# Modulation columns from stationary weight units, in one block with the first projection

### What is the reference?

```python
silu_c, silu_cc = jax.nn.silu(c), jax.nn.silu(c_ctx)
for i in range(DEPTH):
    mod_l = (silu_c @ mod_w[i] + mod_b[i]).reshape(B, 1, N_MOD, D_MODEL)      # mod_w[i]: 1024 x 6144
    mod_c = (silu_cc @ mod_w[i] + mod_b[i]).reshape(1, N_MOD, D_MODEL)
    sh1, sc1, gt1, sh2, sc2, gt2 = [mod_l[:, :, s] for s in range(N_MOD)]
    ...
    u_l = rmsnorm(lat, norm_g[i, 0]) * (1 + sc1) + sh1
    u_c = rmsnorm(cx, norm_g[i, 0]) * (1 + csc1) + csh1
    ...            # layer 0: the mixer's first projection, u @ m_w_in (gates, q, k, v, o)
```

### What was edited?

Four things change in the opening and in `mlstm_in`. (1) In units 0, 2 and 3 the weights become stationary, in blocks of 128 x 128, and the two condition columns move: 32 products of two columns for each unit, which yield columns at once, so the copy of a row and the small products that turned it fall away. The sums of a unit lie in four banks of PSUM, and the addition of the bias becomes two operations. (2) The two halves of a unit have semaphores of their own, and each is waited for apart. (3) Opening and `mlstm_in` become one block, without the barrier between them; semaphores take its place. (4) The gate products follow each chunk of the scaled tokens, as does the split on ScalarE. All token transposes now come behind all unit products on TensorE, as most did before. The diff, with lines that only moved to another indent left out:

```diff
-BY_ROW, BY_VECTOR = (0, 2, 3), 1
-BANK_ORDER = (0, 1, 5, 6, 7, 2, 3, 4)
+BY_TURN, BY_VECTOR = (0, 2, 3), 1
+BANK_ORDER = (0, 1, 2, 3, 5, 6, 7, 4)
...
-def opening(k):
+def opening(k, block):
...
-    first_in = [k.sem(f"first_in{n}") for n in range(FIRST)]
+    first_in = [[k.sem(f"first_in{n}_{h}") for h in range(2)] for n in range(FIRST)]
...
-    with nc.Block() as block:
...
-                    sp.dma_start(staged[n][:, 4 * h:4 * h + 4, :], source).then_inc(first_in[n], 16)
+                sp.dma_start(staged[n][:, 4 * h:4 * h + 4, :], source).then_inc(first_in[n][h], 16)
...  (ScalarE)
-            def copy_row(n):
-                act.wait_ge(row_ready, n + 1)
-                if n >= 2:
-                    act.wait_ge(cols_ready, 1)
-                nc.scalar.activation(rows[0:2, n % 2, :], k.ps[0:2, 2 + n % 2, :], ACT.Copy).then_inc(row_copied, 1)
-
-            copy_row(0)
...
-            for n in range(1, len(BY_ROW)):
-                copy_row(n)
...  (TensorE)
-            def turn_row(n):
-                pe.wait_ge(row_copied, n + 1)
-                for c in range(4):
-                    at = (4 * BY_ROW[n] + c) * 2
-                    last = nc.tensor.matmul(k.ps[:, 4, at:at + 2], rows[0:2, n % 2, c * P:(c + 1) * P], k.ident[0:2, 0:2],
-                                            start=True, stop=True)
+        def products(unit):
+
+            for c in range(KD):
+                if c % 4 == 0:
+                    pe.wait_ge(first_in[unit][c // 4], 16)
+                for b in range(4):
+                    last = nc.tensor.matmul(k.ps[:, 4 + b, 2 * unit:2 * unit + 2], staged[unit][:, c, b * P:(b + 1) * P], k.c_cols[:, c, :],
+                                            start=(c == 0), stop=(c == KD - 1))
             last.then_inc(cols_ready, 1)
...
-            for n, unit in enumerate(BY_ROW):
-                if n >= 2:
+        for n, unit in enumerate(BY_TURN):
+            if n == 2:
                     sum_vector()
-                    pe.wait_ge(row_copied, n - 1)
-                pe.wait_ge(first_in[unit], 32)
-                for c in range(KD):
-                    last = nc.tensor.matmul(k.ps[0:2, 2 + n % 2, :], k.c_cols[:, c, :], staged[unit][:, c, :],
-                                            start=(c == 0), stop=(c == KD - 1))
-                    if c == 3 and n:
-                        turn_row(n - 1)
-                last.then_inc(row_ready, 1)
+            products(unit)
...
-            for c in BANK_ORDER[:5]:
-                turn_tokens(c)
-            turn_row(len(BY_ROW) - 1)
-            for c in BANK_ORDER[5:]:
-                if c == 4:
-                    pe.wait_ge(cols_added, 1)
+        for c in BANK_ORDER:
+            if c >= 4:
+                pe.wait_ge(cols_added, 2)
             turn_tokens(c)
...  (VectorE)
-            dve.wait_ge(first_in[BY_VECTOR], 32)
             for c in range(KD):
+            if c % 4 == 0:
+                dve.wait_ge(first_in[BY_VECTOR][c // 4], 16)
...
+    def raw_ready(engine, c):
+        n = BANK_ORDER.index(c)
+        engine.wait_ge(raw_by_act if n % 2 else raw_by_dve, 2 * (n // 2 + 1))
+
+    return raw_ready, cols_ready, tok_turned
...
-    def split_u_high(self, act):
+    def split_u_high(self, act, raw_ready=None):
         for c in range(KD):
+            if raw_ready:
+                raw_ready(act, c)
             self.nc.scalar.activation(self.k.u_high[:, c, :], self.u_raw[:, c, :], ACT.Copy).then_inc(self.u_high_done, 1)
...
-def mlstm_in(k):
+def mlstm_in(k, block, raw_ready, first_cols_ready, tok_turned):
...
-    with nc.Block() as block:
...
             bg.load_gain(sp, 0)
+        sp.wait_ge(first_cols_ready, FIRST)
             for i in range(2):
                 bg.load(sp, i)
...
-            for c in range(KD):
-                last = nc.tensor.matmul(k.ps[0:32, 0, :], w_gate[:, c, :], k.u_raw[:, c, :], start=(c == 0), stop=(c == KD - 1))
+        for n, c in enumerate(BANK_ORDER):
+            raw_ready(pe, c)
+            last = nc.tensor.matmul(k.ps[0:32, BANK_ORDER[0], :], w_gate[:, c, :], k.u_raw[:, c, :], start=(n == 0), stop=(n == KD - 1))
...
-            w.split_u_high(act)
+        act.wait_ge(tok_turned, KD)
+        w.split_u_high(act, raw_ready)
...
+        def opening_and_mlstm_in():
+
+            with nc.Block() as block:
+                mlstm_in(k, block, *opening(k, block))
+
         order = [
-            lambda: opening(k),
-            lambda: mlstm_in(k),
+            opening_and_mlstm_in,
```

More of the change, by code:

```diff
@@ L368, in opening @@
     own, lb_ready, c_ready, cols_kept = k.sem("setup_chain"), k.sem("lb_ready"), k.sem("c_ready"), k.sem("cols_kept")
-    first_in = [k.sem(f"first_in{n}") for n in range(FIRST)]
-    row_ready, row_copied, cols_ready, scaled = (k.sem("first_" + n) for n in ("row_ready", "row_copied", "cols_ready", "scaled"))
+    first_in = [[k.sem(f"first_in{n}_{h}") for h in range(2)] for n in range(FIRST)]
+    cols_ready, scaled = (k.sem("first_" + n) for n in ("cols_ready", "scaled"))
+    raw_by_dve, raw_by_act = k.sem("first_raw_by_dve"), k.sem("first_raw_by_act")
     cols_added, vector_added = k.sem("first_cols_added"), k.sem("first_vector_added")
@@ new lines, in _, with unit @@
+    @block.sync
+    def _(sp):
+        def unit(n):
+            for h in range(2):
+                source = a["mod_w"][0, h * HALF:(h + 1) * HALF, n * HALF:(n + 1) * HALF].rearrange("(k p) n -> p k n", p=P)
+                sp.dma_start(staged[n][:, 4 * h:4 * h + 4, :], source).then_inc(first_in[n][h], 16)
+        sp.dma_start(k.crows[0:8, :], a["c_ctx"].rearrange("(k p) -> k p", p=P)).then_inc(c_in, 16)
+        sp.dma_start(k.crows[8:16, :], a["c"][0].rearrange("(k p) -> k p", p=P)).then_inc(c_in, 16)
+        unit(0)
+        unit(1)
+        unit(2)
+        sp.dma_start(k.resid[:, 0:2, :], a["ctx"][0].rearrange("(t p) d -> p t d", p=P)).then_inc(k.x_in, 16)
+        sp.dma_start(k.resid[:, 2:4, :], a["x"][0].rearrange("(t p) d -> p t d", p=P)).then_inc(k.x_in, 16)
+        unit(3)
+        k.stream.send(sp, RING)
+        sp.wait_ge(small_in, 96)
@@ new lines, in _ @@
+    @block.gpsimd
+    def _(pool):
+        pool.memset(k.ones[:, :], 1.0).then_inc(made, 1)
+        pool.wait_ge(made, 1)
+        pool.affine_select(out=k.ident[:, :], in_=k.ones[:, :], compare_op=ALU.is_equal, fill=0.0, base=0,
+                           pattern=[[-1, P]], channel_multiplier=1).then_inc(made, 1)
+        pool.affine_select(out=k.before[:, :], in_=k.ones[:, :], compare_op=ALU.is_gt, fill=0.0, base=0,
+                           pattern=[[1, P]], channel_multiplier=-1).then_inc(made, 1)
+        pool.affine_select(out=k.after[:, :], in_=k.ones[:, :], compare_op=ALU.is_gt, fill=0.0, base=0,
+                           pattern=[[-1, P]], channel_multiplier=1).then_inc(made, 1)
+        pool.iota(iota_i[:, 0:384], pattern=[[1, 384]], base=0, channel_multiplier=0).then_inc(iota_made, 1)
+        pool.iota(iota_i[:, 384:400], pattern=[[0, 2], [1, 8]], base=8, channel_multiplier=0).then_inc(iota_made, 1)
+        for i in range(8):
+            size, n = 2 ** i, P // 2 ** i
+            view = same[:, i, :].rearrange("p (b l) -> p b l", l=size)
+            pool.affine_select(out=view, in_=k.ones[:, :].rearrange("p (b l) -> p b l", l=size),
+                               compare_op=ALU.is_ge, fill=0.0, base=0, pattern=[[-size, n], [0, size]],
+                               channel_multiplier=1).then_inc(same_made, 1)
+            pool.wait_ge(same_made, 2 * i + 1)
+            pool.affine_select(out=view, in_=view, compare_op=ALU.is_ge, fill=0.0, base=size - 1,
+                               pattern=[[size, n], [0, size]], channel_multiplier=-1).then_inc(same_made, 1)
+        pool.memset(k.bias_zero, 0.0).then_inc(k.bg.cleared, 1)
@@ new lines, in _ @@
+    @block.scalar
+    def _(act):
+        act.dma_start(k.crows[16:32, :], a["h_lb_raw"][0].rearrange("a (k p) -> (a k) p", p=P)).then_inc(rows_in, 16)
+        act.dma_start(k.vrows[0:64, :], a["norm_g"].rearrange("l n (k p) -> (l n k) p", p=P)).then_inc(rows_in, 16)
+        act.dma_start(k.vrows[64:88, :], a["m_w_conv"][0].rearrange("t (k p) -> (t k) p", p=P)).then_inc(rows_in, 16)
+        act.dma_start(k.vrows[88:96, :], a["m_g_head"][0].rearrange("(k p) -> k p", p=P)).then_inc(rows_in, 16)
+        act.dma_start(k.vrows[96:104, :], a["h_g_head"][0].rearrange("(k p) -> k p", p=P)).then_inc(rows_in, 16)
+        act.dma_start(k.vrows[104:120, :], a["h_b_f"][0].rearrange("a (k p) -> (a k) p", p=P)).then_inc(rows_in, 16)
+        act.dma_start(k.brows[0:2 * KD, :], a["mod_b"][0, 0:2 * D].rearrange("(m p) -> m p", p=P)).then_inc(rows_in, 16)
+        act.wait_ge(c_in, 32)
+        nc.scalar.activation(k.crows[0:16, :], k.crows[0:16, :], ACT.Silu).then_inc(silu_done, 1)
+        for g in range(4):
+            act.dma_start(k.gate_bias[(g // 2) * 8:(g // 2) * 8 + 8, g % 2:g % 2 + 1],
```

(321 more changed lines are left out.)

340 lines of the change are left out of this document (removed).

### What does the profiler show before the change?

The page is one execution under the profiler, slowest core; times in us unless marked ns, Lnnn a source line. Parts: engine busy times, 40 slices in busy tenths (PEclk is TensorE's granted clock), DMA queues, the critical chain, the costliest instruction groups (busy, mean ns, idle before and its releaser), DMA issues. The chain is left out here.

```text
span 1905.5 us, 23744 instructions
## 1 busy us (share of the span) xinstructions
PE 1791.9 (94%) x8836; PEld 1474.9 (77%) x8836; DVE 1364.5 (72%) x1445; ACT 1025.8 (54%) x1237; POOL 133.6 (7%) x138
## 2 busy tenths in 40 slices
PE   7999897899999998899997869999999999999997
PEld 2688676787887877688886758888888888888886
DVE  4676368755554556577449558998989898989898
ACT  2643343532222124422344447888888787878775
POOL 2251120000000000100003020000000000000002
PEclk9999898899999999899999969999999999999999
DMA  7544601544443552344220339999999999999996
GB/s 270 177 145 142 243 1 56 165 134 145 162 140 105 184 188 104 111 166 155 89 89 1 139 126 337 357 404 355 404 352 405 348 408 348 408 350 408 353 407 224
DMA packets 147368, 433.87 MB, mean 228 GB/s; under 512 B 8106, under 2 KB 30802, under 8 KB 147165
## 3 DMA queue, kind: packets, MB, share of 16 engines
q1 hardware_dynamic: 144792, 428.56, 61.0%
q0 software_dynamic: 1152, 4.19, 0.6%
q10 hardware_dynamic: 1350, 0.11, 0.1%
HBM read 416.59 MB, written 16.25 MB: 227 GB/s over the span
## 5 line engine op out<-in xcount | busy, mean ns | idle before, releaser
L2843 DVE TENSOR_TENSOR w_low<-e_ring,w_high 128x1536 fp32r<-128x1536 f32 x383 | 610.9, 1620 | 84.8 <-ACT w_high L2747 83.9
L2747 ACT ACTIVATE w_high<-e_ring 128x1536 fp32r<-128x1536 f32 (+1 forms) x381 | 520.2, 1380 | 157.3 <-PE ps L2665 131.6
L2663 PE MATMUL ps<-w_high,list_h 128*128 128x512 f32 (+1 forms) x768 | 290.3, 378 | 4.2 <-DVE list_l L2861 4.2
L2664 PE MATMUL ps<-w_low,list_h 128*128 128x512 f32 (+1 forms) x768 | 286.6, 373 | 0.0
L2665 PE MATMUL ps<-w_high,list_l 128*128 128x512 f32 (+1 forms) x768 | 286.6, 373 | 0.0
L1724 ACT ACTIVATE fw_high<-ring 128x1024 fp32r<-128x1024 f32 x62 | 65.7, 1060 | 262.2 <-PE ps L1653 190.3
L1775 DVE TENSOR_TENSOR fw_low<-ring,fw_high 128x1024 fp32r<-128x1024 f32 x62 | 76.0, 1225 | 149.5 <-ACT fw_high L1724 149.5
L2663 PEld LDWEIGHTS ps<-w_high,list_h 128*128 128x128 f32 x768 | 144.7, 188 | 25.5 <-issue 4.4
L2665 PEld LDWEIGHTS ps<-w_high,list_l 128*128 128x128 f32 x768 | 144.5, 188 | 21.1
L2664 PEld LDWEIGHTS ps<-w_low,list_h 128*128 128x128 f32 x768 | 144.8, 189 | 20.7
L1651 PE MATMUL ps<-u_high,fw_high 128*128 128x512 f32 x352 | 140.9, 400 | 7.5 <-DVE fw_low L1775 7.5
(11 more groups left out here) (442 smaller groups left out, 3331.9 us busy)
## 6 DMA issues: line engine op xcount, KB each, us to landing
e_ring<-in_e_w_gu_dram SPq DMA_DIRECT2D x96, 1536.0 KB, 8.9
e_ring<-in_e_w_down_dram SPq DMA_DIRECT2D x48, 1536.0 KB, 8.7
bg_area<-in_mod_w_dram SPq DMA_DIRECT2D x72, 512.0 KB, 4.1
e_ring<-in_e_w_gu_dram SPq DMA_DIRECT2D x32, 1024.0 KB, 7.6
ring<-in_f_w_gu_dram SPq DMA_DIRECT2D x22, 1024.0 KB, 7.8
ring<-in_h_w_in_dram SPq DMA_DIRECT2D x10, 2048.0 KB, 8.0
e_ring<-in_e_w_down_dram SPq DMA_DIRECT2D x16, 1024.0 KB, 7.1
ring<-in_m_w_in_dram SPq DMA_DIRECT2D x6, 2048.0 KB, 9.3
```

The costliest lines, as they stand in the source:

```text
L2663: nc.tensor.matmul(out, high[:, f, :], w_high[:, c, :], start=(f == 0), stop=False)
L2664: nc.tensor.matmul(out, high[:, f, :], w_low[:, c, :], start=False, stop=False)
L2747: nc.scalar.activation(piece(k.w_high, p), raw_piece(k, p), ACT.Copy).then_inc(S.high_done, 1)
L2843: nc.vector.tensor_tensor(piece(k.w_low, p), raw_piece(k, p), piece(k.w_high, p).bitcast(F32), ALU.subtract).then_inc(S.low_done, 1)
```

### What were the times without the change?

| | us |
|---|---|
| median of 3 runs | 1909.59 (1908.63 to 1910.3) |
| the profiled execution's own time | 1907.24 |
| its span | 1905.5 |
| TensorE (PE) busy | 1791.9 (94%) |
| its weight loads (PEld) busy | 1474.9 (77%) |
| VectorE (DVE) busy | 1364.5 (72%) |
| ScalarE (ACT) busy | 1025.8 (54%) |

### What was predicted before the run?

TensorE and the arrival of the units set the pace, TensorE bounding what follows. Columns 10 us later, plus 3 to 5 for transposes, less 3 to 4 given back, make 10 to 11 us more: 1920 us, range 1912 to 1924.

### What happened to the run time?

Slower: a run takes 0.68% more time than it did.

| | before | after |
|---|---|---|
| median, us | 1909.11 (1908.06 to 1910.3, 4 runs) | 1922.84 (1918.13 to 1927.84, 4 runs) |
| the profiled execution's own time, us | 1907.24 | 1918.13 |
| its span, us | 1905.5 | 1916.4 |

The ratio is 1.0068, with a 95% interval of 1.0051 to 1.0084: the change makes the kernel slower, by 10 to 16 us. The profiled execution is the fastest of the four.

The account below looks back on a forecast made before the run.

Parts of the forecast that it names:

- The unit: Opening on TensorE: 64 passes at about 0.215 us, 13.8 us a unit, 3.4 for unit 1's sums; columns 10 us later.
- Behind the columns: After the columns: 32 token transposes add 3 to 5 us; chunked gate products and the dropped barrier return 3 to 4.
- From the start of the first projection to the end: After the first projection starts: TensorE bounds what follows, so a shift of that start should reach the end whole.
- The way to the other side: Opening, if the clock rises or holds: columns at about 36, first projection about 11 us earlier, 1899 us; faster 0.13.

### Why was the prediction right?

**The main cause.** The change makes the modulation units stationary, and 32 products of two columns replace eight of 512. Their 64 passes took 13.8 us a unit, 0.215 us a pass. In the run with six wide products put ahead the same passes took about 0.11 us where the granted clock was 0.99 (33 in 3.5 us) and 0.215 where it was 0.50 (64 in 13.79 us, unit 3), so by their times the passes of the changed kernel ran at the low clock, 0.50. Before, the wide products of the first unit were slow at their start too, but the clock rose, by the pass times, and they went on at the high one: the first five passes took 4.42 us and the other eleven 4.90. In the changed kernel the pass times show no rise until the token transposes, at about 59.4 us (4 or 5 passes in each half microsecond before it, 6 or 7 in the two behind it), 49 us after the first unit began. The columns came at 55.06 us instead of 44.99, the first projection started 9.93 us later, with no pause of TensorE between the first unit and it, and the kernel ended at 1922.84 us instead of 1909.11.

**The unit.** The prediction put 13.8 us on a unit, 3.4 us on the sums of unit 1 and the columns at 54.8. The trace has 13.81, 13.79 and 13.79, 3.55, and 55.06. This step was right in mechanism and in size. Two stretches of the profile of before speak for it. In the first, one-column products ran at a granted 1.00 for 3.63 us, and the 512-column passes, 0.39 us each ahead of them, took 0.63 us behind them (from 571.21 on, at 0.50 from 572 to 574 us), although the engine had not paused. The second is weaker: behind its one-column products, at 1.00, TensorE paused twice, for 0.27 and 1.12 us, before the eight slow passes at 0.50. Their weight loads took 1.57 us, 0.20 each. The trace of before shows no pass of the 0.215 us that the prediction adds up; the changed kernel showed it, with 13.81 us for 64 passes.

**That it is the clock.** In the opening of the changed kernel the trace has no record of the clock before its first change, so the step rested on pass times alone. Two runs closed that gap. With six wide products ahead, the first unit began at a granted 0.99 and the clock fell to 0.50 within it, and about 31 weight loads took 3.5 us ahead of the fall and 35 took 7.2 us behind it. With wide products in between, eight narrow passes took 1.71 us where the clock was 0.50 and 0.95 us where it was 1.00. Loads that arrive meanwhile are not the cause: in the changed kernel unit 3 took 13.79 us, as the others did, with almost none running (a DMA share of 0.00 from 44 to 48 us). The trace of before agrees: behind the wide products its passes went from 0.88 us in the first five to 0.45 in the other eleven. What the runs add is that an engine busy with weight loads all the time did not leave the low clock: with wide products ahead the granted clock read 0.50 from 21 to 34 us and from 38 to 51 us, with PE and PEld busy in all 13.0 us of each.

**That it is not the merging of the blocks.** With wide products put back and the rest kept, the kernel took 1903.26 us, a ratio to before of 0.9961 (0.9944 to 0.9978), and the first projection started at 49.42. With the narrow products alone, in the old blocks, it took 1917.2 us, 1.0052 (1.0035 to 1.0069), with the first projection at 69.25. So at the start of the first projection the narrow products cost 18.3 us in the one block (67.69 less 49.42) and 11.5 in the old ones (69.25 less 57.76), and the rest of the change gained 8.3 with wide products (57.76 less 49.42) and 1.6 with narrow ones (69.25 less 67.69). With wide products half of that gain came ahead of the columns (40.88 instead of 44.99): unit 3 began at 29.43 instead of 32.02, and the clock stayed at 1.00 through it, where before it fell around 0.86 us of idle time ahead of the unit. With narrow products the units lie ready long before they are used, so waiting for halves has nothing to give.

**Behind the columns.** The prediction let the token transposes add 3 to 5 us here, and the gates that follow each chunk and the dropped barrier give back 3 to 4. The changed kernel needs 12.63 us from the columns to the first projection and the kernel before 12.77, so the two did cancel. The 32 transposes took 5.9 us, in part at the low clock by their times, where the 12 that came behind the columns before took 1.5, at a granted 1.00: 4.4 more. What was given back is a little larger than forecast, some 4.5 us: TensorE no longer stood still for 3.06 us ahead of the gate products, and these took 7.05 us instead of 8.36, since before they began at a granted 0.50. But the reason was in part another: with the narrow products alone, barrier and all, the idle time was already down to 1.39 us and the gate products at 7.03. The causes that the prediction named gave 1.6 us here; the rest came already without them, behind the longer transposes.

**From the start of the first projection to the end.** Its start moved by +9.9, +11.5 and -8.3 us in the changed kernel, with the narrow products alone, and with the wide ones put back; the medians moved by +13.7, +7.5 and -6.4. The intervals of the ratios, times 1909.67 us, are +9.7 to +16.0, +6.7 to +13.2 and -10.7 to -4.2 us. Each shift lies in its interval, so the times fit a shift that reaches the end whole, as the prediction assumed, but they don't show it to better than some 3 us. What blurs them is the clock further on: the 17 runs of before reach from 1902.21 us at a mean granted clock of 0.965 to 1914.45 at 0.957, and the profiled execution with wide products put back, with its first projection 8.3 us earlier, took 1905.6 us from first to last instruction against 1905.5, at 0.958 against 0.962. So the 3.8 us by which the median of the changed kernel exceeds its shift stay unexplained, and no step of the prediction accounts for them. The fall of the clock to 0.5 behind the products that pick the gates, 6.8 us in the profiled execution of the changed kernel and worth 3.4, does not settle it: that execution is only 10.9 us above the profiled one of before. The fall also came with wide products put back (3.4 us) and with wide products in between (3.4 us), and not before, with narrow products alone or with wide products ahead.

**The way to the other side.** The prediction named 1899 us if the clock rose or held. It did neither: from the low clock it did not rise, by the pass times (13.79 us each for units 2 and 3, as 13.81 for the first), and from the high one, with six wide products ahead, it fell within the first unit, from 0.99 to 0.50 at about 13.8 us. With wide products mixed in it fell all the same at about 12.8 us, and that kernel took 1943.2 us.

### What carries over to other kernels?

Ahead of a swap of the stationary and the moving operand, count passes and weight columns, not only moved columns, and price the pass at the clock that the new stream will have: look in the trace for a stretch of like passes and read what the passes behind it take. TensorE "100% busy" says nothing of its clock: with wide products ahead it was busy in all of 3.5 us at 0.99 and in all of 7.2 us at 0.50. A bundle of changes is worth taking apart: here waiting for halves apart, dropping a barrier and letting the gate products follow each chunk made the kernel 0.4% faster together, and the narrow products in the same change turned that into 0.7% slower. What a part is worth depends on the others: the same parts moved the first projection by 8.3 us with wide products and by 1.6 with narrow ones.

### What did the runs show of the hardware that was not expected?

- The clock behaved differently under the same mix. Four two-column products and one 512-column product in turn let it fall to 0.50 at about 12.8 us, and it stayed there, also from 54 to 63 us with a DMA share of 0.00. From 68 to 82 us of the same execution the same mix went at 1.00 throughout, behind a stretch in which two one-column products and one wide one alternated and in which the clock had risen, at about 63.9.
- Products with weights of only 32 x 16 and 512 moving columns were followed by a fall of the granted clock to 0.5 in three runs (the changed kernel, at 76.5 us for 6.8 us; wide products put back, at 59.3 for 3.4; wide products in between, at 101.5 for 3.4) and by none in the three others, with TensorE busy throughout in all six.
